# Another order of the opening of a two-block model on one core: x loaded first, both inputs turned in halves, the key columns of the weights second

### Which function is being tuned?

```python
silu_c, silu_cc = jax.nn.silu(c), jax.nn.silu(c_ctx)
mod_l = jnp.split((silu_c @ ada_w[0] + ada_b[0])[:, None, :], 6, axis=-1)
h_l = modulate(rmsnorm(x, mix_norm_g[0]), mod_l[0], mod_l[1])      # h * (1 + scale) + shift
mod_c = jnp.split((silu_cc @ ada_w[0] + ada_b[0])[None, None, :], 6, axis=-1)
h_c = modulate(rmsnorm(ctx, mix_norm_g[0]), mod_c[0], mod_c[1])
q_l, k_l, v_l, f_l = split_proj(h_l @ w_in)                         # w_in: 1024 x 2560
q_c, k_c, v_c, f_c = split_proj(h_c @ w_in)                         # only k_c and v_c are used
# then rope on q and k, differential attention over both, a Fourier mix of f, w_out,
# a gated FFN, a convolution block, another FFN, and a second block of four stages
```

### Which lines change?

The queue loads x ahead of the first modulation half. A list gives the order of the units: query columns j = 0, key columns j = 0, query j = 1, key j = 1, then the query and Fourier columns, and the rest. ctx is loaded after the first two units, ahead of the second modulation half. x and ctx are turned and modulated in two halves of 512 model columns: the first half of ctx, with the product of unit 1 and ctx, comes before and around the products of the second modulation half. The modulation of ctx is all on ScalarE (it was half on VectorE). GpSimd's loads wait until the second modulation half is used. One further step, late in the program: the second half of a split of the last stage's weights is made one attention step later (14 for 13). `split_halves`, `split_lo` and `norm_stats` are as before. The diff, cut: turns of heads, bank numbers and the names of semaphore counts are left out.

```diff
+IN_UNITS = [(0, 0), (2, 0), (0, 1), (2, 1), (1, 0), (1, 1), (3, 0), (3, 1), (4, 0), (4, 1)]
+TAKEN = [0, 2, 1, 3]
...
 
+            sp.dma_start(x[:, :, :], t_in["x"][0].rearrange("(t p) d -> p t d", p=P)).then_inc(sem("x_in"), 16)
             for a in range(4):
                 load_item(a, ada_half(a, 0))
...
-            for c in range(2):
-                load_unit(c, in_cols[c](0))
-            for a in range(4):
-                load_item(6 + a, ada_half(a, 1))
-            for c in range(5):
-                for j in range(2 if c >= 2 else 1):
-                    load_unit(2 * c + j if c >= 2 else 2 + c, in_cols[c](j if c >= 2 else 1))
-                if c == 0:
+            for u, (c, j) in enumerate(IN_UNITS):
+                if u == 2:
                     sp.dma_start(ctx_x[:, :, :], t_in["ctx"][0].rearrange("(t p) d -> p t d", p=P)).then_inc(sem("ctx_in"), 16)
+                    for a in range(4):
+                        load_item(6 + a, ada_half(a, 1))
+                load_unit(u, in_cols[c](j))
 
...
+            pool.wait_ge(sem("ada0_used"), ADA0)
...
             load_rows(1)
+            act.wait_ge(sem("x_in"), 16)
+            norm_square("n_x", x, xn)
...
             act.wait_ge(sem("ada0_used"), ADA0 // 2)
             act.activation(ada_rows[:, 0, :], bank[0][:, :], ACT.Copy).then_inc(sem("ada0_rows"), 1)
-            act.wait_ge(sem("x_in"), 16)
-            norm_square("n_x", x, xn)
...
+            def ctx_operand(stage, ks):
+                for n, k in enumerate(ks):
+                    act.wait_ge(*seen("tr", stage, 4 * (n // 2) + 4))
+                    act.activation(ctx_full[:, k, :], bank[4 + n // 2][:, 256 * (k % 2):256 * (k % 2) + 256], ACT.Identity,
+                                   scale=b_col[:, k:k + 1], bias=mcol_ctx[:, k:k + 1]).then_inc(sem("act_full"), 1)
+                for n, k in enumerate(ks):
+                    act.wait_ge(*seen("act_full", stage, n + 1))
+                    act.activation(ctxT_hi[:, k, :], ctx_full[:, k, :], ACT.Copy).then_inc(sem("hi"), 1)
+            split_halves(0)
+            x_hi("n_x", range(4))
...
             for g in range(4):
                 r = 64 * (g % 2)
                 act.dma_start(four_w[r:r + 64, g // 2, r:r + 64], t_in["ev_fourier_w"][0, g]).then_inc(sem("consts_in"), 16)
+            ctx_operand("n_ctx", range(4))
             for n, name in enumerate(("ev_lambda_q1", "ev_lambda_k1", "ev_lambda_q2", "ev_lambda_k2")):
                 act.dma_start(lam_in[:, n, :], t_in[name][0:1, :].broadcast_to([P, 64])).then_inc(sem("consts_in"), 16)
...
...
-            act.wait_ge(sem("ctx_in"), 16)
-            act.wait_ge(*seen("rstd", "n_x", 1))
-            norm_square("n_ctx", ctx_x, ctx_junk)
-            x_hi(range(4, KT))
...
+            def ctx_lows(stage, ks):
...
             norm_stats("n_x", x, xn)
+            rows_turned(1, bank[6])
+            ada0_half(0, bank[1])
             scale_half(0)
             x_quarter(0, 0)
             split_lo(1)
-            split_lo(2)
+            norm_stats("n_ctx", ctx_x, ctx_x)
+            ctx_lows("n_ctx", range(4))
             ada0_half(1, bank[5])
             scale_half(1)
-            for k in range(4, KT):
-                x_full(k)
-                if k > 4:
-                    x_low(k - 1)
-            x_low(KT - 1)
...
-                    dve.wait_ge(*seen("hi", "n_ctx", k + 1))
...
-            norm_stats("n_ctx", ctx_x, ctx_x)
+            split_lo(3)
+            ctx_lows("n_ctx2", range(4, KT))
+            dve.wait_ge(sem("consts_in"), 160)
+            take(0)
             lambda_dots()
-            split_lo(3)
-            take(0)
             split_lo(4)
-            ctx_operand()
+            take(2)
             split_lo(5)
-            ctx_lows()
-            take(1)
-            job_units(0, range(1))
+            job_units(0, (0,))
             split_lo(6)
-            take(2)
             job_units(0, (1,))
             split_lo(7)
-            job_units(0, (2,))
+            take(1)
+            job_units(0, (2, 3))
             split_lo(8)
...
                     a_out(n - 1)
-                if n in (1, 2, 3, 4, 7, 8, 10, 13):
...
                     first = n in (1, 3, 7, 10)
-                    u = BASE["att_in"] + {1: 6, 2: 6, 3: 7, 4: 7, 7: 8, 8: 8, 10: 9, 13: 9}[n]
+                    u = BASE["att_in"] + {1: 6, 2: 6, 3: 7, 4: 7, 7: 8, 8: 8, 10: 9, 14: 9}[n]
...
-            for a in range(4):
-                ada0_products(a)
+            ada0_products(0)
+            turn_rows(1, bank[6])
+            ada0_products(1)
+            ada0_products(2)
+            for k in (0, 2):
+                turn_blocks("n_x", xn, k)
+            ada0_products(3)
             pe.wait_ge(sem("ada_sel"), 1)
             pe.wait_ge(sem("ada0_rows"), 1)
-            ada0_sums(0, bank[2])
-            turn_rows(1, bank[5])
+            ada0_sums(0, bank[1])
+            pe.wait_ge(sem("w_lo_half"), 1)
+            half(0, 0, xT_hi, xT_lo, bank[2:4], None, "n_x", range(NT), (0, 1))
+            unit_wait(0)
+            half(0, 0, xT_hi, xT_lo, bank[2:4], s_used, "n_x", range(NT), (2, 3))
+            pe.wait_ge(sem("ada0_cols"), 2)
+            unit_wait(1)
+            half(1, 0, xT_hi, xT_lo, bank[0:2], None, None, (0,))
+            pe.wait_ge(*seen("full", "n_x", 4))
+            for k in (0, 2):
+                turn_blocks("n_ctx", ctx_x, k)
+            half(1, 0, xT_hi, xT_lo, bank[0:2], None, None, (1,))
             pe.wait_ge(sem("cols_in"), 2)
-            turn_norm("n_x", xn, bank[4:8])
-            def x_chunk():
-                pe.wait_ge(sem("w_lo_half"), 1)
-                half(0, 0, xT_hi, xT_lo, bank[0:2], None, "n_x", range(NT), (0, 1))
-                unit_wait(0)
-                half(0, 0, xT_hi, xT_lo, bank[0:2], s_used, "n_x", range(NT), (2, 3))
-            x_chunk()
-            pe.wait_ge(*seen("full", "n_x", 4))
+            half(1, 0, ctxT_hi, ctxT_lo, bank[6:8], None, "n_ctx", (0,))
+            pe.wait_ge(*seen("act_full", "n_ctx", 4))
             for a in range(4, ADA0):
                 ada0_products(a)
-            pe.wait_ge(sem("ada0_cols"), 2)
-            unit_wait(1)
-            half(1, 0, xT_hi, xT_lo, bank[2:4], None, None, (0,))
+            half(1, 0, ctxT_hi, ctxT_lo, bank[6:8], None, None, (1,), (0, 1))
             pe.wait_ge(sem("ada0_rows"), 2)
             ada0_sums(1, bank[5])
-            half(1, 0, xT_hi, xT_lo, bank[2:4], s_used, None, (1,))
+            turn_blocks("n_x2", xn, 4)
+            half(1, 0, ctxT_hi, ctxT_lo, bank[6:8], s_used, None, (1,), (2, 3))
             pe.wait_ge(sem("ada0_cols"), 4)
+            turn_blocks("n_x2", xn, 6)
+            pe.wait_ge(sem("w_lo_half"), 2)
+            half(2, 1, xT_hi, xT_lo, bank[2:4], None, "n_x2", range(NT), (0, 1))
+            unit_wait(2)
+            half(2, 1, xT_hi, xT_lo, bank[2:4], s_used, "n_x2", range(NT), (2, 3))
+            for k in (4, 6):
+                turn_blocks("n_ctx2", ctx_x, k)
+            unit_wait(3)
+            half(3, 1, xT_hi, xT_lo, bank[0:2], sem("in_lat"))
+            pe.wait_ge(*seen("act_full", "n_ctx2", 4))
             turn_rows(2, bank[5])
             pe.wait_ge(sem("consts_in"), 160)
             for m in range(2):
                     ins = pe.matmul(bank[4][:, 256 * m + P * f:256 * m + P * f + P], four_c[:, m, :], four_w[:, f, :],
                                     start=True, stop=True)
             ins.then_inc(sem("four_gmm"), 1)
-            unit_wait(2)
-            half(2, 1, xT_hi, xT_lo, bank[0:2], s_used, "n_x")
-            pe.wait_ge(sem("four_gs"), 1)
-            pe.wait_ge(sem("cols_in"), 3)
-            turn_norm("n_ctx", ctx_x, bank[4:8])
-            unit_wait(3)
-            half(3, 1, xT_hi, xT_lo, bank[2:4], s_used)
+            half(3, 1, ctxT_hi, ctxT_lo, bank[6:8], None, "n_ctx2", (0,))
```

More of the change, by code:

```diff
@@ L147 @@
         _r += _count
-WHOLE = {"ss": NT, "ms": 1, "rstd": 1, "xn": NT, "tr": 2 * KT, "full": KT, "hi": KT, "lo": KT}
+FIRST_HALF = {"ss": NT, "ms": 1, "rstd": 1, "xn": NT}
 SPLIT = {"full": KT, "hi": KT, "lo": KT}
@@ L858, in _ @@
                 act.dma_start(four_w[r:r + 64, g // 2, r:r + 64], t_in["ev_fourier_w"][0, g]).then_inc(sem("consts_in"), 16)
+            ctx_operand("n_ctx", range(4))
             for n, name in enumerate(("ev_lambda_q1", "ev_lambda_k1", "ev_lambda_q2", "ev_lambda_k2")):
                 act.dma_start(lam_in[:, n, :], t_in[name][0:1, :].broadcast_to([P, 64])).then_inc(sem("consts_in"), 16)
[L862 to L871, removed]
             act.wait_ge(sem("ada0_used"), ADA0)
             act.activation(ada_rows[:, 1, :], bank[4][:, :], ACT.Copy).then_inc(sem("ada0_rows"), 1)
-            act.wait_ge(sem("ctx_in"), 16)
-            act.wait_ge(*seen("rstd", "n_x", 1))
-            norm_square("n_ctx", ctx_x, ctx_junk)
-            x_hi(range(4, KT))
[L878 to L892, removed]
+            split_halves(2)
+            x_hi("n_x2", range(4, KT))
```

(63 more changed lines are left out.)

119 lines of the change are left out of this document (35 added, 84 removed).

### Where does the old version spend its time?

One profiled execution on the slowest core, in us unless ns is written; L12 is line 12 of the kernel. 1 busy time (PEld: TensorE's weight loads), 2 busy tenths in 40 slices (PEclk: granted clock), 3 DMA queues, 4 the chain that ended last, 5 costly groups with the idle time before them and its releaser, 6 DMA issues.

```text
span 924.6 us, 12495 instructions
## 1 busy us (share of the span) xinstructions
PE 886.5 (96%) x4399; PEld 699.8 (76%) x4399; DVE 715.3 (77%) x1060; ACT 469.7 (51%) x784; POOL 137.5 (15%) x202
## 2 busy tenths in 40 slices
PE   3999999999999999999989999999999999999997
PEld 1688766777888888778767888888877887878875
DVE  1598689688767767889788778678699898977575
ACT  2462358565444444473295434444455776545762
POOL 0011130315000120022211220120001210001000
PEclk9899999999999999999999999999999999999999
DMA  9996844278998898757736898898866456795101
GB/s 347 382 389 240 284 174 153 83 278 302 403 353 273 306 333 275 249 188 238 246 133 238 301 341 302 273 335 296 291 230 241 147 182 205 246 370 186 40 24 46
DMA packets 121325, 229.37 MB, mean 248 GB/s; under 512 B 8699, under 2 KB 64734, under 8 KB 121274
## 3 DMA queue, kind: packets, MB, share of 16 engines
q1 hardware_dynamic: 94800, 141.57, 43.5%
q0 software_dynamic: 24304, 86.49, 26.6%
q10 hardware_dynamic: 2170, 0.64, 0.3%
HBM read 227.60 MB, written 1.08 MB: 247 GB/s over the span
## 4 chain that ended last, share of the span: by engine, by line
PE 70%; DVE 17%; issue 4%; ACT 4%; DMA 3%; SPq 0%; POOL 0%; ACTq 0%; DVEq 0%; POOLq 0%
PE bank L2249 20%; PE bank L2251 20%; PE bank L2250 20%; DVE w_lo L1359 3%; DVE job_sum L1376 1%; DMA x<-x_dram 1%; DVE w_lo L1494 1%; DMA w_land<-ev_w_in_dram 1%; PE bank L2915 1%; DVE mx L1661 1%; PE bank L2690 1%; PE bank L2322 1%; ACT w_hi L738 1%; DVE x L1438 1%; ACT xfull L1147 1%
## 5 line engine op out<-in xcount | busy, mean ns | idle before, releaser
L2249 PE MATMUL bank<-w_hi,xT_hi 128*128 128x512 f32 x784 | 314.7, 401 | 5.2 <-DVE xT_lo L1507 2.2
L2251 PE MATMUL bank<-w_hi,xT_lo 128*128 128x512 f32 x784 | 306.3, 391 | 0.0
L2250 PE MATMUL bank<-w_lo,xT_hi 128*128 128x512 f32 x784 | 305.8, 390 | 0.0
L1359 DVE TENSOR_TENSOR w_lo<-w_land,w_hi 128x2048 fp32r<-128x2048 f32 x107 | 245.4, 2296 | 76.7 <-ACT w_hi L738 76.5
L738 ACT ACTIVATE w_hi<-w_land 128x2048 fp32r<-128x2048 f32 x107 | 204.5, 1915 | 105.9 <-PE bank L2251 97.7
L2249 PEld LDWEIGHTS bank<-w_hi,xT_hi 128*128 128x128 f32 x784 | 147.5, 188 | 42.7 <-issue 7.2
L2251 PEld LDWEIGHTS bank<-w_hi,xT_lo 128*128 128x128 f32 x784 | 147.3, 188 | 31.9
L2250 PEld LDWEIGHTS bank<-w_lo,xT_hi 128*128 128x128 f32 x784 | 147.8, 188 | 27.9
L1376 DVE SCALAR_TENSOR_TENSOR job_sum<-a_land,silu_c,job_sum 128x1024 f32<-128x1024 f32 x112 | 144.5, 1290 | 6.5 <-DMA a_land<-ada_w_dram 2.0
L2249 PE MATMUL bank<-w_hi,hT_hi 128*128 128x512 f32 x164 | 64.9, 396 | 0.1
L2251 PE MATMUL bank<-w_hi,hT_lo 128*128 128x512 f32 x164 | 64.0, 390 | 0.0
(11 more groups left out here) (370 smaller groups left out, 1151.7 us busy)
## 6 DMA issues: line engine op xcount, KB each, us to landing
w_land<-ffn_w_dram SPq DMA_DIRECT2D x132, 512.0 KB, 5.6
a_land<-ada_w_dram POOLq DMA_DIRECT2D x40, 1024.0 KB, 5.8
a_land<-mod_w_dram POOLq DMA_DIRECT2D x24, 1024.0 KB, 6.1
w_land<-od_pw_w_dram SPq DMA_DIRECT2D x24, 512.0 KB, 4.8
w_land<-ev_w_in_dram SPq DMA_DIRECT2D x20, 512.0 KB, 10.5
w_land<-ada_w_dram SPq DMA_DIRECT2D x16, 512.0 KB, 9.8
a_land<-kv_mod_w_dram POOLq DMA_DIRECT2D x8, 1024.0 KB, 6.7
w_land<-rg_w_in_dram SPq DMA_DIRECT2D x16, 512.0 KB, 6.0
```

The lines of the kernel that those rows point to most:

```text
L1359: dve.tensor_tensor(w_lo[PLACE[u]][:, :], w_land[n % N_LAND][:, :], w_hi[PLACE[u]][:, :].bitcast(F32), ALU.subtract).then_inc(s_lo, 1)
L2249: pe.matmul(dst, hi, whi, start=start, stop=False)
L2250: pe.matmul(dst, hi, wlo, start=False, stop=False)
L2251: return pe.matmul(dst, lo, whi, start=False, stop=stop)
```

### How fast was the old version?

| | |
|---|---|
| median of 3 runs | 926.57 us (926.43 to 927.1) |
| the profiled execution | 926.29 us, its span 924.6 us, mean granted clock 0.995 |
| TensorE (PE) busy in the span | 886.5 us, 96% |
| VectorE (DVE) busy | 715.3 us, 77% |
| ScalarE (ACT) busy | 469.7 us, 51% |
| DMA | 229.37 MB, mean 248 GB/s |

### What was expected?

Loads and their chain bound the kernel up to the first product; TensorE is nearly full from about 42 us. Terms -2.6 - 1.7 + 1.5 = -2.8 us, plus 0.2 us of small gains, gave 923.6 us, range 921.0 to 926.5.

### Faster or slower?

The kernel now needs 0.86% more time.

| | before | after |
|---|---|---|
| median, compared side by side | 927.10 us (926.43 to 927.56, 6 runs) | 934.95 us (934.44 to 935.27, 6 runs) |
| ratio after / before, 95% interval | | 1.0086 (1.0076 to 1.0096) |
| span of the profiled execution | 924.6 us | 933.1 us |
| mean granted clock | 0.995 | 0.992 |

The kernel became 7.9 us slower. A gain of 3.0 us was forecast: 923.6 from the 926.57 known then. The busy line of the page after shows that the engines have about the same work (TensorE the same 4399 matmuls, in 888.3 us and not 886.5; VectorE 713.3 us and not 715.3). The span grew by 8.5 us; 1.8 us of that is TensorE's matmuls taking longer, and the rest is idle time of TensorE.

A forecast was written before the change was run, and what follows sets the result against it.

The forecast's parts named there:

- most of the lead should stay: Behind the opening: same work, TensorE busy 784 of 804 us, so most of the 2.8 us gain was to last.
- The first product, forecast 2.6 us earlier: Opening: with x first, modulation sums copied at about 18.6 us, xfull at about 20.9, first product about 23.5, not 26.16.
- The waits at the second half: Second modulation half: TensorE's waits for last unit and sums go (-1.7 us); second half of x, one chain, adds 1.0.
- The forecast wait between units 0 and 1: Opening: nothing fills TensorE between these units while VectorE makes the second `w_lo`, a new wait of +0.5 us.
- The step near the end, priced at nothing: Last stage's weights: the moved split was given no gain or loss in the forecast.
- The rival with the slower time: 45 to 65 us: late unit 3, query rotation, ctx rests, weights; TensorE loses about 5 us. Slower by over 0.2%: chance 0.10.

### Why was the prediction wrong?

**The main cause.** The kernel became 7.9 us slower (ratio 1.0086) because the diff also moved TensorE's read-out of the first modulation job behind one and a half units of ctx products. VectorE, whose only accumulator that job fills, sat idle 8.4 us before it could begin the next job; TensorE then idled 7.6 us for that job's sums, behind the first scores of the attention, and resumed at half clock. Moved ahead of the ctx products, the read-out gave 925.84 us; moved behind them in the kernel before, with the old opening, it gave 936.83 us. In sum, by the ratios: late read-out about +9.5 us (1.0086 against 0.9984), step near the end about -1.3 us (0.9984 against 0.9998, intervals that overlap), opening -0.2 us with an uncertainty of 0.8 us; together +8.0 us.

**The step that failed** is "behind it work is the same, [...] so most of the lead should stay". It counted the amount of work behind the opening and put the cost of its new order at nothing; that order, the late read-out, cost about 9.5 us. The amount of work was the same; its order was not. The high busy share of TensorE was read as proof that nothing else binds there. It said only that the other engines were in time in the old order. Before the change VectorE was busy 19.44 of 20 us from 65 to 85 us, and a chain of eight `job_sum` steps with loads between them stood behind one buffer and one read-out. The start of job 1 had little slack: with the read-out early it began at 96.95 us, ended 0.5 us before TensorE wanted it, and TensorE did not wait; at 103.10 it waited 5.0 us and at 104.81 7.6 us.

**The first product, forecast 2.6 us earlier, came 1.46 us earlier.** The sums of the first modulation half were copied at 19.62 us and not at 18.6. The prediction moved them by the landing of the loads alone (+2.5 us), but no wait of TensorE shows in the trace from its first modulation product, at 12.37 us, to its last, and the turn of x's first half stood ahead of that last one. The products began at 12.37 and not 10.29 us because the squares of x and a second table load of ScalarE came before Silu, and the first eight took 1.93 us, the last eight 1.07. Silu put ahead again did not cure it: the products began at 9.86 us and the sums were still copied at 19.50. With TensorE also kept busy by throw-away transposes the sums came at 18.85 us and the first product at 23.87, though the modulation products began at 12.49 us. So the late start alone does not explain 19.62 us, and TensorE's slow stretch is the likelier cause; the transposes from 9 us on were not tried without Silu ahead.

**The clock was left out of the sum.** With x turned long before, nothing kept TensorE busy ahead of its first product; it idled 3.31 us, and 13 matmuls ran at 1.2 GHz, before the change 4. With the read-out early and this stretch filled with 14 throw-away transposes, no matmul was slow and the time fell from 925.84 to 924.94 us. The opening alone, with the read-out early and the step near the end undone, came to 926.78 us beside 926.95, and not 2.8 us lower. The later first product (1.1 us), nine more slow matmuls (1.8 us, an estimate from their spacing) and a forecast wait that did not show (-0.5 us) are 2.4 us of the 2.6 missing; this sum is argued from the traces, and only the transposes test a part of it.

**The waits at the second half were right.** Both old ones (0.88 and 0.86 us) went, and the new one was forecast at 1.0 us and measured 1.00. The forecast wait between units 0 and 1 (0.5 us) did not show while the matmuls of unit 0 were slow; with them at full clock it came up with 1.1 us.

**The step near the end, priced at nothing,** moved half a split of weights one attention step later. It removes a wait of 1.1 us of TensorE for ScalarE's exponentials. Undone in the changed kernel, the ratio rose from 1.0086 to 1.0096, with intervals that overlap; alone in the kernel before it gave 0.9993 (0.9985 to 1.0002), so its worth in time is not settled.

**The rival with the slower time** (about 929 us) looked for the loss in late units, rotations and job loads before 65 us. None of these occurred: letting the job loads go early again changed nothing (925.83 and 925.84 us). It was right that VectorE's order was the risk, and wrong about which wait and where.

### What carries over to other kernels?

When work is reordered on an engine that is always busy, look in the diff for short instructions that moved and give another engine its buffer back, and follow that engine to its next consumer: here 0.6 us of matmuls moved by 8 us cost 9.5 us, 60 us behind the place that the change was about. Price an earlier start by what the next wait and the clock take back; here throw-away work in an idle stretch ahead of the first dense products was worth 0.9 us, and the reordered opening by itself nothing that could be measured. With the read-out early, Silu first, TensorE kept busy and two splits moved, the new opening reached 921.56 us, 0.6% below the kernel before.

### What was not expected of the hardware?

- An idle stretch of 3.3 us ahead of the first product went with 13 matmuls at the low clock (0.43 us apart, not 0.23), and 14 transposes of the identity, 1.73 us of work, removed all of them.
- Delay of one hand-over between engines came back enlarged: 1.1 to 1.2 us of time for each us (925.84, 932.88 and 934.95 us at starts of 96.95, 103.10 and 104.81 us), with a clock of 0.50 from 121 to 124 us behind the idle time that it makes.
- 2 MB more of loads, which filled the DMA engines from 36 to 46 us (share 1.04 and not 0.65), cost nothing that could be measured (925.83 and 925.84 us).
- Modulation products that began 2.5 us earlier (9.86 and not 12.37 us) had their sums copied only 0.1 us earlier. TensorE turned x's first half in 1.97 and not 1.09 us there, while the windows give a granted clock of 1.00: the durations show what that row does not.
